# Three projections of the 32-row tile stream 32 columns in place of 128

**Trace summary.** The page is one execution under the profiler, slowest core; times in us unless marked ns, Lnnn a source line. Parts: engine busy times, 40 slices in busy tenths (PEclk is TensorE's granted clock), DMA queues, the critical chain, the costliest instruction groups (busy, mean ns, idle before and its releaser), DMA issues. The chain is left out here.

```text
span 2438.2 us, 22936 instructions
## 1 busy us (share of the span) xinstructions
PE 1917.0 (79%) x7392; PEld 1124.0 (46%) x7392; DVE 1510.4 (62%) x3470; ACT 596.1 (24%) x1631; POOL 723.1 (30%) x697
## 2 busy tenths in 40 slices
PE   7989897899896876996787689858776788787655
PEld 6855674457544642443562234446432334553211
DVE  0021208786655478867659876655797655758956
ACT  3231011311241122532122244301222332013211
POOL 0000000443323133324234533322344223334533
PEclk9988999999977998978899998789988777899888
DMA  7831654999869777879999977699998665999987
GB/s 248 299 111 52 194 203 143 418 421 398 317 273 339 310 303 284 318 270 362 410 404 398 378 292 295 269 394 404 419 364 355 258 240 220 410 413 389 355 324 298
DMA packets 139303, 765.00 MB, mean 314 GB/s; under 512 B 18608, under 2 KB 42464, under 8 KB 52016
## 3 DMA queue, kind: packets, MB, share of 16 engines
q0 software_dynamic: 78336, 570.46, 59.1%
q1 hardware_dynamic: 27632, 161.42, 17.6%
q10 hardware_dynamic: 33216, 31.67, 4.0%
HBM read 744.77 MB, written 18.30 MB: 313 GB/s over the span
## 5 line engine op out<-in xcount | busy, mean ns | idle before, releaser
L646 POOL DMA_INDIRECT ring<-in_uv,stage x544 | 668.7, 1229 | 1249.5 <-issue 384.4
L1259 PE MATMUL acc<-ring,diag 128*128 128x512 f32 (+1 forms) x1268 | 706.2, 709 | 235.4 <-DVE diag L1593 119.1
L1582 DVE CUSTOM_DVE_ANT_0 ring<-ring,xb 128x1024 f32<-128x1024 f32 x544 | 648.6, 1220 | 137.3 <-DMA ring<-in_uv,stage 120.3
L1259 PEld LDWEIGHTS acc<-ring,diag 128*128 128x128 f32 (+1 forms) x1268 | 267.0, 221 | 626.0 <-issue 303.5
L920 ACT ACTIVATE gel<-dots 128x1 f32<-128x1 f32 x544 | 102.5, 200 | 892.8 <-DVE dots L1582 877.5
L1607 DVE SCALAR_TENSOR_TENSOR vsum<-ring,coefd,vsum 128x1024 f32<-128x1024 f32 x222 | 285.3, 1285 | 8.8 <-DVE coefd L1600 0.8
L1034 PE MATMUL pz<-F,wbuf 128*128 128x416 f32 (+1 forms) x656 | 243.0, 530 | 24.4 <-ACT F L781 19.0
L1034 PEld LDWEIGHTS pz<-F,wbuf 128*128 128x128 f32 (+1 forms) x656 | 125.6, 194 | 137.8 <-issue 137.8
L664 POOL COPY stage<-idx 128x4 int32<-128x4 int32 x136 | 51.7, 380 | 437.9 <-DVE gw L1538 417.9
L1600 DVE TENSOR_SCALAR coefd<-gel,gw 128x1 f32<-128x1 f32 x227 | 47.5, 209 | 143.3 <-ACT gel L920 142.9
L1593 DVE TENSOR_SCALAR diag<-ident,gel,gw 128x128 f32<-128x128 f32 x159 | 54.8, 353 | 99.7 <-ACT gel L920 97.4
(11 more groups left out here) (312 smaller groups left out, 2185.2 us busy)
## 6 DMA issues: line engine op xcount, KB each, us to landing
wbuf<-in_w_z SPq DMA_DIRECT2D x52, 1024.0 KB
wbuf<-in_w_q SPq DMA_DIRECT2D x40, 1024.0 KB
wbuf<-in_w_pa SPq DMA_DIRECT2D x20, 1024.0 KB
wbuf<-in_w_o SPq DMA_DIRECT2D x20, 1024.0 KB
wbuf<-in_w_pb SPq DMA_DIRECT2D x20, 512.0 KB
ring<-in_uv,stage POOLq DMA_INDIRECT x544
zT<-F ACTq DMA_DIRECT2D x28, 208.0 KB, 5.3
wbuf<-in_w_sk SPq DMA_DIRECT2D x5, 1024.0 KB
```

What stands on the lines that cost most here:

```text
L646: pool.indirect_dma_start(out=ring[:, slot, :], out_offset=None, in_=d["uv"], in_offset=bass.IndirectOffsetOnAxis(ap=stage[:, a, k:k + 1], ...
L1259: last = nc.tensor.matmul(acc[0:nq, c * 512:(c + 1) * 512], diag[:, parity, 0:nq], ring[:, slot, D + c * 512:D + (c + 1) * 512], start=Fal ...
L1582: nc.vector.tensor_tensor_reduce(out=u, in0=u, in1=xb[:, t % 2, :], scale=1.0, scalar=0.0, op0=ALU.mult, op1=ALU.add, accum_out=dots[:, sl ...
```

**Timings so far.**

- time, median of 3 runs: 2449.16 us (2440.04 to 2457.5)
- profiled execution, its time / its span: 2440.04 us / 2438.2 us
- TensorE matmul busy: 1917.0 us (79%), 7392 records
- TensorE weight loads: 1124.0 us (46%)
- VectorE busy: 1510.4 us (62%)
- ScalarE busy: 596.1 us (24%)
- GpSimd busy: 723.1 us (30%)
- DMA: 765.00 MB, mean 314 GB/s
- gathers (q0): 570.46 MB, 59.1% of the 16 engines' span

**Computes.**

```python
x = x + (sigmoid(g_A) * (o_A @ w_pa) + sigmoid(g_B) * (o_B @ w_pb)) @ w_o
# _peer, for xb = RMSNorm(x):
q = (xb @ wq).reshape(PEER_BLOCK, PEER_HEADS, 2, D_QUERY // 2)
sc = jnp.einsum("nhpc,hpkc->nhpk", q, subkeys)
...            # top 16 of the sums of the two best 16: eidx, g
ue = jnp.take(u, eidx, axis=0)
act = jax.nn.gelu(jnp.einsum("nhkd,nd->nhk", ue, xb), approximate=False)
ve = jnp.take(v, eidx, axis=0)
out = jnp.einsum("nhk,nhkd->nd", g * act, ve)
```

**Patch.**

`streamed(t)`, which returned 128 for every tile, is gone. The matmuls of w_pa, w_pb and peer_wq stream `nq` columns: 128 for tiles 0 to 3, as before, and 32 for tile 4. The readers of the results took `nq` columns before too.

```diff
-            def streamed(t):
-
-                return P
-
...
-                            last = nc.tensor.matmul(banks(t)[f % 4][:, 0:streamed(t)], wa[:, k, j * P:(j + 1) * P],
-                                                    fa(t).oaT[:, k, 0:streamed(t)], start=(k == 0), stop=(k == 7))
+                            last = nc.tensor.matmul(banks(t)[f % 4][:, 0:nq], wa[:, k, j * P:(j + 1) * P],
+                                                    fa(t).oaT[:, k, 0:nq], start=(k == 0), stop=(k == 7))
...
-                            last = nc.tensor.matmul(banks(t)[f % 4][:, P:P + streamed(t)], wb[:, k, j * P:(j + 1) * P],
-                                                    fa(t).obT[:, k, 0:streamed(t)], start=(k == 0), stop=(k == 3))
+                            last = nc.tensor.matmul(banks(t)[f % 4][:, P:P + nq], wb[:, k, j * P:(j + 1) * P],
+                                                    fa(t).obT[:, k, 0:nq], start=(k == 0), stop=(k == 3))
...
-                            last = nc.tensor.matmul(banks(t)[f % 4][:, 0:streamed(t)], w[:, k, j * P:(j + 1) * P],
-                                                    fa(t).xbT[:, k, 0:streamed(t)], start=(k == 0), stop=(k == 7))
+                            last = nc.tensor.matmul(banks(t)[f % 4][:, 0:nq], w[:, k, j * P:(j + 1) * P],
+                                                    fa(t).xbT[:, k, 0:nq], start=(k == 0), stop=(k == 7))
```

**Effect.** New time over old: 1.0085, so slower.

The kernel with the change took 2468.99 us (median of 10 runs, 2456.73 to 2483.71) beside 2448.48 us (10 runs, 2438.33 to 2459.66) of the kernel before. The ratio is 1.0085, with a 95% interval of 1.0059 to 1.0110: slower by 0.85%, about 20.5 us. The profiled execution after has a span of 2451.3 us beside 2438.2 us.

A forecast was written before the change was run, and what follows sets the result against it. The prediction took full DMA engines to bound the stretch of the narrowed projections. Of 26 us of TensorE time removed it gave the path 3 us: 2449 - 3 = 2446 us, with a range of 2430 to 2464 us.

The forecast's parts named there:

- A narrow record takes about 0.07 us, so 26 us of TensorE time are removed: Tile 4's three narrowed projections: 448 records at 0.07 us, read from transposes, take 31 us in place of 57.
- The DMA engines are full, so the path hardly sees what TensorE does: Tile 4's projections, 2087 to 2199 us: DMA share 0.99 to 1.03, so little of the 26 us reaches the end.
- The strongest way to the other side is the clock, 2474 us: Accumulating matmuls behind tile 4's projections slow toward twice 0.45 us a record, up to 25 us net; slower by over 1%: 0.07.
- the rival: The clock case: narrow matmuls lower TensorE's clock, accumulations behind them pay, about 2474 us; chance of slower by over 1%: 0.07.
- the 93 records from 2199 to 2240 us: Records behind the projections, taken as accumulating matmuls; with some after, to cost up to 25 us net at the lower clock.
- The attention of the same tile, at a clock of 0.74: Tile 4's attention, streaming in short pieces at 0.74 against 1.00 in the query projection, taken as evidence for the clock case.
- 3 us off the path, 2446 us: Whole kernel: of 26 us of TensorE time removed, 3 us lie on the path, 2449 - 3 = 2446 us.

**Why the prediction was wrong.**

The main cause: streaming 32 columns in place of 128 let TensorE's clock fall from a granted 1.00 to 0.55 while tile 4's w_q projection ran, and six of its eight chunks (256 columns of w_q each, 32 matmul records, two to a float32 matmul) took 7.01 us each in place of 3.73 to 3.84. That stretch alone grew from 39.2 to 54.0 us, and the whole kernel by 20.5. With w_q alone narrow the kernel lost 16.7 us, and its chunks of 7.01 us had no wait for weights; with w_pa and w_pb alone narrow it lost 0.2. With 512-column matmuls of no use added to the same narrow ones, the clock stayed at 1.00 in w_q, the stretch took 42.4 us and the kernel 8.8 us more than before, where the change cost 20.8 (both by the ratio of the times): more work, less time.

**"A narrow record takes about 0.07 us, so 26 us of TensorE time are removed": wrong, and the first step that failed.** At the full clock 32 narrow records took 3.65 us, 0.114 each, where the wide ones took 3.84 at most, 0.120. Over 448 records that is under 3 us, not 26. Both pay for a load of 128 columns of weights. The row of such loads in the kernel before, and one in the kernel after at the lower clock:

```profile
2189.62 3.65 PEld L1225 LDWEIGHTS ps<-F,wbuf 128*128 128x128 f32 x32 [1.32 <-DMA wbuf<-in_w_q]
```

```profile
2166.47 6.90 PEld L1221 LDWEIGHTS ps<-F,wbuf 128*128 128x128 f32 x32 [0.41 <-issue]
```

The loads alone took 3.65 us for 32 before, which is what the 32 narrow records took with them (3.75 with 64 columns), and 6.90 of the 7.01 us at the lower clock. The rows of before had this already: w_q's loads were busy for 29.27 of the 30.54 us of its matmuls. The 0.07 was read from the transposes, and they are no measure for it: a transpose of the program leaves one record, a float32 matmul two (16 matmuls of the loop stand as 32 records), and the transposes here load from 32 partitions (four loads in 0.32 us). Which of these makes them faster was not tried. The Trainium skill, "TensorE: Matmul & The Clock Gate", section "LDWEIGHTS (loading the stationary operand)", gives a load time that goes with the number of columns of the weights; for 128 of them its formula makes 107 ns, an estimate. The trace comes near it for the projections at the full clock (3.65 us for 32 loads, 0.114 each) and not for the transposes (0.08), nor at the lower clock (6.90 us for 32, 0.216).

**"The DMA engines are full, so the path hardly sees what TensorE does": right for the kernel before (a DMA share of 0.99 in w_q), and wrong for a loss.** That full DMA bounds what a faster TensorE could bring is argued and not tested, as no run here made it faster; it doesn't protect from a slower one. TensorE was busy for 31 of 39 us in the w_q stretch, so the slack was 8 us. TensorE's busy time grew by 21.1 us; 6.3 of them came out of the idle time and 14.8 were added to the stretch, and the DMA share fell from 0.99 to 0.80. In w_pa and w_pb, with TensorE busy for 26.6 of 35.9 us, the slack was about enough: with these two alone narrow the clock fell to 0.57 and the kernel still took 1.0001 times the time before.

The traces show how this loss reaches the gathers too, which don't need w_q at all. ScalarE takes its work in the order of the plan: it copies the two results of a w_q chunk (L894) and only then does the gelus of the experts (L920). VectorE's `coefd` and sum wait for the gelu, and the gather into a ring slot waits for VectorE's sum. The timeline of the kernel after, one such turn:

```profile
2192.07 0.20 ACT L894 ACTIVATE F<-pz 128x32 f32<-128x32 f32 x1 [3.70 <-PE pz L1221]
2195.48 0.20 ACT L894 ACTIVATE F<-pz 128x32 f32<-128x32 f32 x1 [3.21 <-PE pz L1221]
2195.58 0.29 ACT L920 ACTIVATE gel<-dots 128x1 f32<-128x1 f32 x2
...
2195.80 0.21 DVE L1596 TENSOR_SCALAR coefd<-gel,gw 128x1 f32<-128x1 f32 x1 [9.36 <-ACT gel L920]
...
2198.13 1.46 POOL L646 DMA_INDIRECT ring<-in_uv,stage  x1 [10.89 <-DVE vsum L1603]
```

And the same turn, behind the sixth of the eight chunks, in the kernel before:

```profile
2188.53 0.20 ACT L894 ACTIVATE F<-pz 128x32 f32<-128x32 f32 x1 [1.59 <-PE pz L1225]
2188.62 0.29 ACT L920 ACTIVATE gel<-dots 128x1 f32<-128x1 f32 x2
2188.85 0.21 DVE L1600 TENSOR_SCALAR coefd<-gel,gw 128x1 f32<-128x1 f32 x1 [6.08 <-ACT gel L920]
...
2191.18 1.46 POOL L646 DMA_INDIRECT ring<-in_uv,stage  x1 [7.61 <-DVE vsum L1607]
```

So TensorE's pace is handed to ScalarE, from there to VectorE (9.36 us of waiting in place of 6.08) and to GpSimd (10.89 in place of 7.61), and the same ten gathers are spread over 54.0 us in place of 39.2. Over the whole w_q stretch GpSimd waited for VectorE's sum for 12.9 us before and 21.8 after; with the wide matmuls added and the clock at 1.00 it was 13.7. That this coupling, and not only the late front itself, carries the loss to the end was read from the traces and not tested by a kernel without it.

**"The strongest way to the other side is the clock, 2474 us": the right cause with the cost in the wrong place.** The time was 2469 us, but the accumulating matmuls behind the projections, which were to pay, took 7.13 us for 16 before and after. The narrow matmuls themselves paid, 7.01 us a chunk in place of 3.65, as their loads went from 3.65 to 6.90 us for 32. That cost stood in the sum as nothing. Priced there, from the rows of before, the rival would have been strong: 0.120 us a record already seen at 1.00, twice that as an estimate for the lower level, and no gain to set against it. Its own price was misread besides: of the 93 records from 2199 to 2240 us only 61 are accumulations, the other 32 are the scores (3.8 us together), so that its nearness to 2469 us is luck. The attention of the same tile, at a clock of 0.74, was weaker evidence than the prediction took it for: it has short streams, but 96 of the 333 records of that window stream 512 columns, and they have 59 of its 85 busy us. A chance of 0.07 for slower by over 1% and a range that ended at 2464 us gave the rival too little.

The Trainium skill's "TensorE: Matmul & The Clock Gate", section "Part 1: The HAM clock gate (the "warmup" mystery)", says that the clock is gated by how busy TensorE has been. Here the trace doesn't agree if busy is read as the profile's busy time: TensorE was busy for 51.69 of 54.00 us in the w_q stretch, more than before (30.57 of 39.20), and had the lower clock.

**"3 us off the path, 2446 us": wrong in sign**, from the steps above: hardly any saving in TensorE time to begin with (under 3 us), and the price of the lower clock on the narrow matmuls, 14.8 us in w_q, left out of the sum. The 20.5 us measured stand against it.

**What to carry to other kernels.**

- Before narrowing a matmul, see what bounds a record: with float32 weights of a full 128 columns and 128 columns streamed, fewer columns brought next to nothing here (3.65 us in place of 3.73 to 3.84 for 32 records, whose loads alone took 3.65). Shrinking such a matmul would mean doing something about the loads, which was not tried.
- Columns without use can pay for themselves: w_q took 39.2 us with 128 columns at a clock of 1.00 and 54.0 with 32 at 0.55. Look at the granted clock of the stretch, and of nearby stretches with short streams, before cutting them; price the lower level on every record of the stretch, the cut ones first.
- "The other resource is full" says nothing against a loss. Ask how much slack the engine has (here 8 us of 39) and who waits in order behind it.

**What the hardware showed that was not expected.**

- TensorE's clock fell while it hardly waited (at most 0.30 us at a time in w_q): with 32 columns the stretch had a clock of 0.55 at 51.69 us busy of 54.00; with 64 columns it held 1.00 for 13.4 us and then stood at 0.52. With wide matmuls between the narrow ones it stayed at 1.00 for 42.4 us.
- The low clock was not the narrow streams' alone. In the kernel before, with 128 columns, a w_pa chunk behind a wait for weights took 5.44 us in place of the 3.73 to 3.84 at the full clock, and the granted clock around it (2114 to 2120 us) was 0.72:

```profile
2114.19 5.44 PE L1180 MATMUL pz<-F,wbuf 128*128 128x128 f32 x32 [2.74 <-DMA wbuf<-in_w_pa]
```

- The unchanged part varies by more than the effect. The five profiled kernels with an edit and the kernel before are the same up to the first w_pa matmul, and reached it at 2080.6 to 2102.6 us, 22 us apart. Stretches between two events of one trace told the cause; the spans alone (2438.2 before, 2451.3 with the change, 2469.9 with w_q alone narrow, 2447.0 with w_pa and w_pb alone, 2458.7 with 64 columns, 2459.6 with wide matmuls added) would have misled.
